# A two-block transformer kernel: the opening panels of five feed-forward parts multiply un-normalised activations and are scaled when they leave the accumulator

### Which function is being tuned?

```python
# first block, the end of each layer, then after the last layer
h = h + g1 * merge_branches(ya, yb, yc, gates, w_a_o, w_b_o, w_c_o, w_out)
h = h + g2 * swiglu(modulate(rms_norm(h, norm2_w), sh2, sc2), w_ffn_in, w_ffn_out)
...
return rms_norm(h, final_norm_w)

def swiglu(u, w_ffn_in, w_ffn_out):
    gate, up = jnp.split(u @ w_ffn_in, 2, axis=-1)      # 1024 -> 2 x 2816
    return (jax.nn.silu(gate) * up) @ w_ffn_out

# second block
for l in range(DEPTH):
    x = layer_norm(ALPHA * x + 0.5 * swiglu_2(x, ffn1_w_in[l], ffn1_w_out[l]), ln_g[l, 0], ln_b[l, 0])
    mix = hybrid_mixer(x, ...)
    x = layer_norm(ALPHA * x + mix, ln_g[l, 1], ln_b[l, 1])
    x = layer_norm(ALPHA * x + 0.5 * swiglu_2(x, ffn2_w_in[l], ffn2_w_out[l]), ln_g[l, 2], ln_b[l, 2])
```

### Which lines change?

In five feed-forward parts (the one of the first block's last layer, and the four of the second block) the norm is no longer finished before the first hidden panel. The activations are multiplied by the norm's weight, rounded and split, without the division by the root mean square (`xd`; in a layer norm the mean is subtracted first). The first four hidden panels multiply these; the gate and up sums are multiplied by the reciprocal on their way out of PSUM (`gs`, `us`), where two extra columns carry the product of the bias. The matmuls that sum the squares stand between the chunks of the first panel. The normalised operands are made during the next panels and used from the fifth on. The last output panel of a part goes output tile by output tile instead of half by half; the matmuls for the mean move into it (or into the last panel of the attention's output projection). The zero writes shrink to 32 columns, once; ahead of the layer-normed parts stand ten matmuls on zeros. In the gated linear attention the query panel of the last layer is computed for 256 tokens instead of 512.

```diff
+        xd, _ = at(y_at, "xd", [P, KD, 3 * S], F32R)
+        XD_LO = 3 * S // 2
...
+            def clear_banks():
+
+                for b in range(4):
+                    pe.matmul(bank[b][:, 0:32], ones_b, zero[:], start=True, stop=True)
+
+            def ffn(tag, p0, t0, ops, last=False, fresh=None, evacuated=None, mids=None, tz=None, means=False):
 
                 fh, fl, cols = ops
+                nb = None if tz is None else raw_cols(fresh)
+
+                def raw_steps(c, p, half, ks):
+
+                    w = [w_[p % 3][:, 1024 * half:1024 * half + 1024].rearrange("p (k n) -> p k n", k=8) for w_ in (whi, wlo)]
+                    dst = bank[4 + 2 * c + half][:, 0:nb]
+                    for k in ks:
+                        xr_h, xr_l = xd[:, k, 0:nb], xd[:, k, XD_LO:XD_LO + nb]
+                        pe.matmul(dst, w[0][:, k, :], xr_h, start=k == 0, stop=False, skip_group_check=True)
+                        pe.matmul(dst, w[1][:, k, :], xr_h, start=False, stop=False, skip_group_check=True)
+                        m = pe.matmul(dst, w[0][:, k, :], xr_l, start=False, stop=k == 7, skip_group_check=True)
+                    return m
+
+                def raw_entry():
+
+                    open_panel(pe, p0)
+                    for k in range(8):
+                        pe.wait_ge(*dve_done.at((fresh, "lo", k)))
+                        raw_steps(0, p0, 0, (k,))
+                        m = raw_steps(0, p0, 1, (k,))
+                        if k == 7:
+                            m.then_inc(panel_used, 1)
+                        pe_sum(pe, fresh, 8, 0, slice(0, S), (k,))
+                    open_panel(pe, p0 + 1)
+                    raw_steps(1, p0 + 1, 0, range(8))
+                    raw_steps(1, p0 + 1, 1, range(8)).then_inc(panel_used, 1)
+                    pe.wait_ge(*act_done.at((fresh, "std")))
+                    clear_banks()
...
+                if tz is None and evacuated is None:
                     pe.wait_ge(*act_done.at((fresh, "std")))
                     for _ in range(3):
                         zero_banks()
...
+                    if tz is not None and t - t0 in (2, 3):
+                        pe.wait_ge(up_scaled, tz + t - t0 - 1)
+                        raw_steps(c, p, 0, range(8))
+                        raw_steps(c, p, 1, range(8)).then_inc(panel_used, 1)
+                        return
+                    if tz is not None and t - t0 == 4:
+                        pe.wait_ge(up_scaled, tz + 3)
...
-                    for j in range(2):
-                        for n in range(8):
-                            w0 = 1024 * j + P * n
-                            dst = bank[n // 2][:, S * (n % 2):S * (n % 2) + S]
-                            pe.matmul(dst, hi[:, w0:w0 + P], hidh[:, s_, j, :], start=False, stop=False, skip_group_check=True)
-                            pe.matmul(dst, hi[:, w0:w0 + P], hidl[:, s_, j, :], start=False, stop=False, skip_group_check=True)
-                            m = pe.matmul(dst, lo[:, w0:w0 + P], hidh[:, s_, j, :], start=False, stop=False, skip_group_check=True)
-                            if final and j == 1 and n in (1, 3, 5):
-                                m.then_inc(*pe_done.tick((tag, "acc", n // 2)))
-                    m.then_inc(panel_used, 1)
...
+                    for j, n in ([(j, n) for n in range(8) for j in range(2)] if final else [(j, n) for j in range(2) for n in range(8)]):
+                        w0 = 1024 * j + P * n
+                        dst = bank[n // 2][:, S * (n % 2):S * (n % 2) + S]
+                        pe.matmul(dst, hi[:, w0:w0 + P], hidh[:, s_, j, :], start=False, stop=False, skip_group_check=True)
+                        pe.matmul(dst, hi[:, w0:w0 + P], hidl[:, s_, j, :], start=False, stop=False, skip_group_check=True)
+                        m = pe.matmul(dst, lo[:, w0:w0 + P], hidh[:, s_, j, :], start=False, stop=False, skip_group_check=True)
+                        if (j, n) == (1, 7):
+                            m.then_inc(panel_used, 1)
+                        elif final and j == 1 and n in (1, 3, 5):
+                            m.then_inc(*pe_done.tick((tag, "acc", n // 2)))
+                        if final and means and j == 1 and n in (3, 5):
+                            layer_means(tag, (n - 3, n - 2))
+                    if final and means:
+                        layer_means(tag, (4, 5, 6, 7))
...
-                    hidden(0, p + 3, per, it, t + 2, step)
+                    hidden(0, p + 3, per, it, t + 2, step, fresh)
...
-                hidden(0, p0, 0, 0, t0, 0, fresh)
-                hidden(1, p0 + 1, 0, 0, t0 + 1, 0)
+                if tz is not None:
+                    raw_entry()
+                else:
+                    hidden(0, p0, 0, 0, t0, 0, fresh)
+                    hidden(1, p0 + 1, 0, 0, t0 + 1, 0)
                 if evacuated is not None:
                     pe.wait_ge(*dve_done.at(evacuated))
-                    zero_banks()
-                n = 4 if last else 5
-                with repeat(pe, n) as it:
-                    body(p0 + 2, 6, it, t0 + 2, 4)
+                    clear_banks()
+                n, first = (4 if last else 5), int(tz is not None)
+                if first:
+                    body(p0 + 2, 0, 0, t0 + 2, 0, None, (fresh, "norm"))
+                with repeat(pe, n - first) as it:
+                    body(p0 + 2 + 6 * first, 6, it, t0 + 2 + 4 * first, 4)
...
+            def layer_means(tg, ks):
+                for k in ks:
+                    pe.wait_ge(*dve_done.at((tg, "u", k)))
+                    pe.matmul(bank[ln_bank(tg)][:, 0:S], ones[:], h[:, k, 0:S], start=k == 0, stop=k == 7
+                              ).then_inc(*pe_done.tick((tg, "mean", k)))
...
-                g = generic_f(tg, p0, [(0, P), (P, P)], 8, 256, slice(0, T), xh, xl, 0)
+                g = generic_f(tg, p0, [(0, P), (P, P)], 8, 256, slice(0, TM), xh, xl, 0)
...
-                    stage(pe, "pe", ("norm2", l), ("out", l))
-                    pe_sum(pe, ("norm2", l), 8, 6, slice(0, TM))
-                    end("pe", ("norm2", l))
                     tg = ("ffn", l, 0)
-                    ffn(tg, base[tg], FT * site[0], (xh, xl, slice(0, S)), last=True, fresh=("norm2", l))
+                    ffn(tg, base[tg], FT * site[0], (xh, xl, slice(0, S)), last=True, fresh=("norm2", l), tz=4 * (site[0] - 2))
...
-            stage(pe, "pe", "block2", ("ffn", L - 1))
-            pe_sum(pe, "final", 8, 6, slice(0, S))
-            end("pe", "block2")
-            prev = "block2"
-
-            def layer_norm_pe(tg):
-                for k in range(8):
-                    pe.wait_ge(*dve_done.at((tg, "u", k)))
-                    pe.matmul(bank[ln_bank(tg)][:, 0:S], ones[:], h[:, k, 0:S], start=k == 0, stop=k == 7
-                              ).then_inc(*pe_done.tick((tg, "mean", k)))
-                pe_sum(pe, tg, 8, ln_bank(tg) + 1, slice(0, S))
+            prev = "final"
...
+                                    layer_means(to, range(6))
...
+                            if j == 3:
+                                layer_means(to, (6, 7))
                         tg = to
-                        layer_norm_pe(tg)
...
+                    if prev != "final":
+                        zero_products(1, 10)
+                    ffn(tg, base[tg], FT * site[0], (xh, xl, slice(0, S)), last=last, fresh=prev, tz=4 * (site[0] - 2), means=True)
                     site[0] += 1
-
-                    layer_norm_pe(tg)
+                    if which == 1 or last:
+                        pe_sum(pe, tg, 8, ln_bank(tg) + 1, slice(0, S))
...
+            def raw_operands(tag):
+
+                for k in range(8):
+                    wait_raw(act, tag, k)
+                    act.activation(xd[:, k, 0:S], h[:, k, 0:S], ACT.Copy, scale=raw_factor(tag, k)).then_inc(*act_done.tick((tag, "hi", k)))
+                    act_square(act, tag, k, h[:, k, 0:S], slice(0, S))
+                act.activation(tiny[:, 6:7], eps[:, 0:1], ACT.Sqrt)
+
+            def raw_stat(tag):
+
+                act_std(act, tag, 8, slice(0, S), raw_eps(tag), D, 0)
+                act.activation(tiny[:, 7:8], eps[:, 0:1], ACT.Silu)
+
+            def normed_hi(tag, ks):
+
+                for k in ks:
+                    act.wait_ge(*dve_done.at((tag, "x", k)))
...
+                    raw = tz is not None and t - t0 < 4
+                    if raw:
+                        act.wait_ge(gate_scaled, tz + t - t0 + 1)
+                    else:
+                        act.wait_ge(panel_used, it * per + (p + 1))
...
+                    elif raw_bias(norm) is None:
+                        act.activation(sg[:, c, :], gs[:, c, :], ACT.Silu).then_inc(silu_done, 1)
+                    else:
+                        act.activation(sg[:, c, :], gs[:, c, :], ACT.Silu, bias=tiny[:, 2 * c:2 * c + 1]).then_inc(silu_done, 1)
...
+                    step(p0 + 2)
```

(212 more changed lines are left out.)

100 lines of the change are left out of this document (54 added, 46 removed).

### Where does the old version spend its time?

One profiled execution on the slowest core, in us unless ns is written; L12 is line 12 of the kernel. 1 busy time (PEld: TensorE's weight loads), 2 busy tenths in 40 slices (PEclk: granted clock), 3 DMA queues, 4 the chain that ended last, 5 costly groups with the idle time before them and its releaser, 6 DMA issues. The chain is left out here.

```text
span 2973.4 us, 53484 instructions
## 1 busy us (share of the span) xinstructions
PE 2815.5 (95%) x20993; PEld 2515.8 (85%) x20993; DVE 1386.2 (47%) x2415; ACT 1236.2 (42%) x1822; POOL 1122.3 (38%) x461
## 2 busy tenths in 40 slices
PE   7999999999999999899999998999889999988998
PEld 5667777788899999685889998998779989977898
DVE  4453543433633535536455435434754353466433
ACT  3321133433444545322455444444544444454443
POOL 1002021122455554110335454454526555543553
PEclk9998999999999999999999999999999999999999
DMA  6562352333466665210446565564326656622463
GB/s 221 175 215 79 114 135 86 82 95 106 144 197 184 184 190 169 65 56 18 111 105 188 167 185 170 155 184 142 106 65 199 194 155 187 198 86 86 143 187 96
DMA packets 574896, 417.92 MB, mean 141 GB/s; under 512 B 36694, under 2 KB 552476, under 8 KB 574748
## 3 DMA queue, kind: packets, MB, share of 16 engines
q1 hardware_dynamic: 574748, 415.88, 47.6%
HBM read 414.78 MB, written 2.88 MB: 140 GB/s over the span
## 5 line engine op out<-in xcount | busy, mean ns | idle before, releaser
L578 POOL TENSOR_TENSOR wlo<-raw,whi 128x768 fp32r<-128x768 f32 (+2 forms) x357 | 1022.7, 2867 | 1614.1 <-ACT whi L569 1613.6
L601 PE MATMUL psum<-xh_n,whi 128*128 128x256 f32 (+2 forms) x2880 | 828.2, 288 | 26.9 <-DVE rtmp L2958 8.9
L578 DVE TENSOR_TENSOR wlo<-raw,whi 128x1280 fp32r<-128x1280 f32 (+2 forms) x357 | 539.0, 1510 | 617.3 <-ACT whi L569 616.7
L602 PE MATMUL psum<-xl_n,whi 128*128 128x256 f32 (+2 forms) x2880 | 814.1, 283 | 0.0
L603 PE MATMUL psum<-xh_n,wlo 128*128 128x256 f32 (+2 forms) x2880 | 813.8, 283 | 0.0
L569 ACT ACTIVATE whi<-raw 128x2048 fp32r<-128x2048 f32 (+2 forms) x357 | 650.6, 1823 | 314.5 <-PE psum L989 151.1
L601 PEld LDWEIGHTS psum<-xh_n,whi 128*128 128x128 f32 (+1 forms) x2880 | 546.3, 190 | 57.6 <-issue 27.5
L603 PEld LDWEIGHTS psum<-xh_n,wlo 128*128 128x128 f32 (+1 forms) x2880 | 544.4, 189 | 4.0
L602 PEld LDWEIGHTS psum<-xl_n,whi 128*128 128x128 f32 (+1 forms) x2880 | 543.4, 189 | 3.7
L987 PE MATMUL psum<-hidh,whi 128*128 128x256 f32 x1232 | 343.1, 278 | 0.7 <-DVE hidl L2524 0.7
L989 PE MATMUL psum<-hidh,wlo 128*128 128x256 f32 x1232 | 342.9, 278 | 0.0
(11 more groups left out here) (358 smaller groups left out, 4419.1 us busy)
## 6 DMA issues: line engine op xcount, KB each, us to landing
raw<-in_ffn_w_in SPq DMA_DIRECT2D x176, 512.0 KB
raw<-in_w_in SPq DMA_DIRECT2D x136, 512.0 KB
raw<-in_w_ffn_in SPq DMA_DIRECT2D x132, 512.0 KB
raw<-in_w_mod SPq DMA_DIRECT2D x96, 512.0 KB
raw<-in_ffn_w_out SPq DMA_DIRECT2D x88, 512.0 KB
raw<-in_w_ffn_out SPq DMA_DIRECT2D x66, 512.0 KB
raw<-in_w_out SPq DMA_DIRECT2D x40, 512.0 KB
raw<-in_w_a_o SPq DMA_DIRECT2D x16, 256.0 KB
```

The costliest lines, as they stand in the source:

```text
L578: eng.tensor_tensor(wlo[slot][:, c0:c1], raw[raw_at[p0] % 3][:, c0:c1], whi[slot][:, c0:c1].bitcast(F32), ALU.subtract).then_inc(sem_, 1)
L601: pe.matmul(dst, sh, mh, start=start and n == 0, stop=False, skip_group_check=True)
L602: pe.matmul(dst, sh, ml, start=False, stop=False, skip_group_check=True)
```

### How fast was the old version?

| what | value |
|---|---|
| time, median of 3 runs | 2964.18 us (2963.49 to 2969.25) |
| profiled execution, its own time | 2975.17 us |
| span of its trace | 2973.4 us |
| busy PE / DVE / ACT / POOL | 2815.5 (95%) / 1386.2 (47%) / 1236.2 (42%) / 1122.3 us (38%) |
| granted TensorE clock, mean | 0.979 of full speed |

### Faster or slower?

The kernel now needs 0.71% more time.

The changed kernel takes 2988.76 us (median of 6 runs, 2981.09 to 3003.95) where the kernel before takes 2968.35 us in the runs beside it: a ratio of 1.0071, 95% interval 1.0037 to 1.0106. Run again later it took 2989.86 us, ratio 1.0075 (1.0042 to 1.0108). It is slower by some 20 us; 38 us faster was forecast.

A forecast was written before the change was run, and what follows sets the result against it. TensorE, busy 95% of the span, was taken as the bound, with only the norms' cost at the seams to regain. Gains of 18, 10, 5, 3 and 5 us made 41, less 3 for stalls: 38 us, 2926 us, range 2910 to 2946.

The forecast's parts named there:

- That TensorE bounds the kernel and the norms' gaps are what can be won: Whole kernel: TensorE is busy 95% of the span, so only what the norms cost it at the seams can be regained.
- 10, 5 and three times 6: Feed-forward entries: gains of 10 us at the final norm, 5 at norm2, 6 at each of three layer-normed entries.
- I take off 3 us for new stalls: Opening turn: 3 us lost because VectorE must make eight normalised chunks and scale four panels there.
- The way to lose that the prediction named: Panels three to five, all five parts: VectorE's single queue delays TensorE over 9 us each, 2972 us; slower given 0.04.
- The query panel with half its columns: Query panel: its 48 matmuls lose half their columns, a gain of 5 us.
- The means moved into the last output panel: Three other seams: moving the means into the last output panel gains 3 us.

### Why was the prediction wrong?

The change was forecast to save 38 us and cost 20 us. The main cause is that the normalisation did not go away: it moved from the gap ahead of a feed-forward part into the part's opening turn (its first eight panels), where VectorE and ScalarE could not do it in time beside their standing work. In each of five parts TensorE waits twice, for 32 us in all, and its granted clock is down to 0.50 behind the longer wait. With only the operations left out that make the normalised chunks, the kernel took 2953.8 us, 36 us less than the changed kernel and 0.56% less than the kernel before (ratio 0.9944, interval 0.9921 to 0.9968).

**That TensorE bounds the kernel and the norms' gaps are what can be won** was right. Up to the end of the first output panel the five entries are 35.7 us shorter (14.0 at the final norm, 6.8 at the first block's norm2, 4.7 to 5.3 at the three layer norms). The forecast had 33 us there (10, 5 and three times 6): two terms were too low and three too high, so the sum came closer than its terms.

**"I take off 3 us for new stalls"** is the step that failed. The prediction saw that VectorE must make eight normalised chunks and scale four tiles in the opening turn, but did not add that work up against the time that a panel leaves. TensorE uses up a panel of weights in 5.8 us, and for each one ScalarE has to make its rounded high part, VectorE and GpSimd its low part, the remainder. With four chunks and a tile between two panels VectorE alone was busy 8.07 us, where it had 3.61 us without the chunks. Some 1.5 us of that it was held up behind GpSimd's low part; without them about 6.5 us are left (an estimate from these two numbers), still too much. Hand-overs made it worse: for a chunk VectorE scales, ScalarE rounds, VectorE subtracts; for a tile VectorE scales, ScalarE applies the silu, VectorE multiplies, ScalarE rounds, VectorE subtracts. VectorE and ScalarE wait for each other between these steps, VectorE 2.5 us in a period. So ScalarE started the high parts 10.6 us apart. Two such periods put the sixth panel 4.1 to 4.8 us late and the seventh 1.6 to 2.6 us; with the half clock that follows the term measured 48.7 us instead of 3.

**The way to lose that the prediction named**, VectorE holding TensorE up in panels three to five of each part by over 9 us, with a chance of 4%, had the engine and the size: the loss measured 8.9 to 10.7 us in each part. The place and the way were others. Panels three to five went through with a single wait of over 1 us in the five parts; it was panels six and seven that stood, waiting for weights whose preparation VectorE's chunks had pushed back.

**The queue's order** is not the cause. With the preparation of the panels put ahead of the chunks, the waits for low parts vanished and waits for the chunks (21.4 us) and scaled tiles (13.8 us) took their place; the kernel took 2988.8 us, the same. The work between two panels has to shrink or to be spread over more of them.

**The smaller terms.** The query panel with half its columns was forecast at 5 us and gave 5.5: from its first product to the first one behind it TensorE took 11.28 us before and 5.73 after. The means moved into the last output panel were forecast to save 3 us at three other seams. From the start of that panel to the next stage's first product these took 24.1, 23.7 and 23.5 us before and 24.1, 24.1 and 23.2 after, so the move brought nothing there.

**What stays open.** 36 us gained at the entries, 5.5 at the query panel and 49 lost in the opening turns account for 8 of the 20 us. The kernel without the chunks points the same way: its stalls are gone, yet it is only 19 us under the kernel before (2972.5 us in the runs beside it), not the 41 that entries and query panel show. One candidate is the pace of feed-forward products, which start 113.3 or 117.8 ns apart; the difference makes 7 us in a part. In the first trace of the changed kernel, and in that of the kernel without the chunks, the two parts of the first layer, which keep their finished norms, ran at the slower pace and were 10 us longer. The change narrows four bank clears (zero writes) in these parts, from 512 columns to 32. With that alone in the kernel before, the first of the two parts ran at the slower pace and the time rose by a ratio of 1.0024 (1.0002 to 1.0047). But with wide clears back in the changed kernel both parts ran at the quicker pace and the kernel took 2991.3 us, no less. So the pace is not shown to be the rest; no run separated it from the granted clock of other stages.

### What carries over to other kernels?

When work is moved out of a gap and behind a busy engine, add up the helper engines' work in the stretch where it lands, per panel, with every hand-over from engine to engine in it. The busy share of the whole run hides this: VectorE is busy 48% of the changed kernel, but 76% of the two periods that made TensorE wait, and what it did there was 8.1 us of work where a panel leaves 5.8. Helper engines that also feed the main engine's next inputs have one rate to keep, here one panel in 5.8 us, and any extra work is to be spread until that rate holds. A wait that moved from one producer to another when the queue was reordered, at an unchanged time, meant here that the work between was too much, not that it stood in the wrong order.

### What did the runs show of the hardware?

Matmuls of 256 columns, each with a weight load, settled at one of two paces at the same granted clock of 1.00: 113.3 or 117.8 ns from start to start (532 or 512 products in 60 us). The pace is kept through most of a part. In the first layer's two parts it changed at four clears of 32 columns between two panels in 10 of 10 cases (eight times to 117.8, twice to 113.3), and behind four clears of 512 columns it was 113.3 in 6 of 6. That is no rule for such clears: at the final norm's entry, where 32-column clears stand between two panels of 256-column products, the pace changed in one of five traces and stayed at 117.8 in four, and between the 258-column products of the other four entries the spacing was 120.8 ns on both sides in all 20. No trace shows what in the engine is different between the two paces.

GpSimd's low part of a panel took 1.83 us when VectorE's low part of the same panel came after it and 3.15 us when the two ran side by side. VectorE's first two chunk operations behind it took 2.46 us together, the first 2.06 and the second 0.47; the first ended 0.28 us behind GpSimd. The first opening turn of the changed kernel, GpSimd then VectorE:

```profile
1658.10 1.83 POOL L584 TENSOR_TENSOR wlo<-raw,whi 128x768 fp32r<-128x768 f32 x1 [9.73 <-ACT whi L575]
...
1672.37 3.15 POOL L584 TENSOR_TENSOR wlo<-raw,whi 128x768 fp32r<-128x768 f32 x1 [2.62 <-ACT whi L575]
```

```profile
1672.33 1.49 DVE L584 TENSOR_TENSOR wlo<-raw,whi 128x1280 fp32r<-128x1280 f32 x1 [1.38 <-ACT whi L575]
1673.74 2.46 DVE L2693 SCALAR_TENSOR_TENSOR ap__141<-h,mul,stat 128x256 f32<-128x256 f32 x2
```

GpSimd's 3.15 us are its 1.83 plus about VectorE's 1.49, and GpSimd ends at 1675.52, shortly before VectorE's pair at 1676.20. That is an exclusive turn, not a shared rate, as the Trainium skill has it in "SBUF — State Buffer", section "Who interferes with whom", for operations of VectorE with two inputs in SBUF; these rows agree. It added about 1.5 us to each group of four chunks in the opening turn.
